# Odd projection in another order of columns, with the recurrent block and the rotary stage between its blocks

## The chip, the cores and the metric

The kernel runs on one core of a Trainium2 chip. The metric is the device time of one execution in microseconds (us). The engines are TensorE (PE in the rows; PEld is its weight load), VectorE (DVE), ScalarE (ACT), GpSimd (POOL) and SyncE (SP). Each runs its own instruction stream in order; semaphores order the streams against each other.

## The reference

One step of a two-layer decoder for a prompt of 512 tokens and 8 sample sequences of 8 tokens, 576 columns in all. The odd layer runs a recurrent block (C) beside an attention that selects keys by an indexer (D); both take their input from one projection, and both outputs go into one projection:

```python
pc, pd = split_cols(h @ o_w_in, [2 * C_W, P_D])          # h = rms_norm(x)
# C: gate_pre, xin = split(pc); causal convolution of width 4 over xin, then
gx = sigmoid(blockwise(x, wx) + bx); ga = sigmoid(blockwise(x, wa) + ba)
log_a = 8 * ga * log_sigmoid(lam);  a = exp(log_a)
mult = sqrt(-expm1(2 * log_a));  mult = where(pos == 0, 1, mult)
h_t = a_t * h_(t-1) + x * gx * mult                      # scan over the tokens
yc = h * gelu(gate_pre)
# D: q, k, v, qi, ki, wi = split(pd); rotary turn of q, k, qi and ki
score = sum over heads of relu(qi . ki) * wi;  attend to the keys of the top-k scores
x = x + concat(yc, yd) @ o_w_out
```

Outputs besides y are, among others, the last states of the convolution (conv) and of the scan (h), and k, v and ki.

## The kernel before

**Projections.** `split_product` computes x @ W in FP32 precision out of three products of rounded parts. The odd projection (`G_OIN`) has 17 blocks of 128 output columns; each is 8 x 3 x 2 = 48 matmuls on TensorE into one of two pairs of PSUM banks (0 to 3). For block c + 2, ACT rounds the weights (`high`, L395) and DVE subtracts to get the low part (`low`, L401); both parts have two slots, so `high` for c + 2 waits until block c is done (`block_done`). DVE then takes block c out of PSUM times the root of the norm (L481, `out_taken`). The loop body of ACT (`loop_high`) waits for block c, converts block c + 2, and then calls `after(it, c)` if there is one; that of DVE (`split_take`) subtracts, takes and calls `after`. Behind block 0 TensorE also sums the squares for the norm (`norm_pe`, L530). `rounds` writes the first four and the last blocks out and loops over the others.

**C.** `c_dve`, `c_act` and `c_pe` start when all 17 blocks are taken (`taken(G_OIN)`). DVE computes the convolution, four tiles of ten operations (L1643, L1650), and a short series for log_sigmoid(lam); TensorE the gates (L1720), ACT their sigmoids (L1699), then a = exp (L1703) and tanh (L1706). DVE makes 1 - a^2 = -2 tanh / (1 - tanh) with a reciprocal (L1674), ACT its square root (L1710), DVE the products (L1676, L1679) and the scans (L1686).

**Rotary stage.** TensorE multiplies by a signed permutation (`d_rope_pe`, L1765 to L1775), GpSimd turns the four tiles of q (`d_rope_pool`, L1797 to L1800) and DVE k, qi and ki (`d_rope_dve`, L1806 to L1817). Behind it TensorE transposes v and others, DVE copies them (L1822 to L1831, `d_ready`), and TensorE starts the scores (L1844).

**The queue of GpSimd** around this is in the order: constants (L2319), wait for `taken(G_OIN)`, late loads (`late_in`: gate weights, states, rotary table), store of conv, store of v, 64 loads of index pages (`index_pages`, L2037, 16 each for sequences 1, 3, 5 and 7), `d_rope_pool`, store of h, and then the loads of the memory and of key and value pages. SyncE loads the pages of the even sequences. Each store adds 16 to `stored`; `STORED["c"]` is the count with conv, v and h, and DVE waits for it ahead of L1822.

## Time and profile before

| | us |
|---|---|
| median of 3 runs (lowest, highest) | 2634.45 (2632.68, 2635.73) |
| profiled execution, its own time | 2629.63 |
| its span in the trace | 2628.0 |
| busy in the span: TensorE / DVE / ACT / GpSimd | 2182.0 / 1139.4 / 555.4 / 195.8 |

All times of rows are from the profiled execution, in us from the start of its span. Busy times say how much an engine worked, not whether it was waited for; the chain of waits says who ended last at each moment.

### The profile page before, as it was taken

The numbers are of one execution on the slowest core, as the hardware profiler recorded it, in microseconds if no ns is written. First come the engines' busy times: TensorE is split into PE (matmuls) and PEld (weight loads), VectorE is DVE, ScalarE is ACT, GpSimd is POOL, SyncE is SP. The second block draws the span as 40 slices with busy tenths as digits, with TensorE's granted clock in tenths as the row PEclk, the third lists the DMA queues.
The fourth block names the chain that finished last, engine by engine and source line by source line (L and its number), as shares of the span: only waits on it lengthen the run. The fifth ranks groups of instructions, "written<-read, shape, count | busy, mean of one in ns | idle before, by whom it ended". The sixth has DMA issues, their size and how long they took to land.

```text
span 2628.0 us, 42440 instructions
## 1 busy us (share of the span) xinstructions
PE 2182.0 (83%) x17560; PEld 1948.6 (74%) x17560; DVE 1139.4 (43%) x1436; ACT 555.4 (21%) x799; POOL 195.8 (7%) x316
## 2 busy tenths in 40 slices
PE   7976399489989999999995284666799899999996
PEld 6974299389759999999994132444487599999995
DVE  3225743631143444422323679996231434444222
ACT  2120222021033222211212131211130322222111
POOL 0000021100000000000002611002300000000000
PEclk9985699799999999999997576787899999999998
DMA  3220000026242222222221302111425322222220
GB/s 132 80 91 2 0 3 4 19 73 233 96 160 73 81 80 80 89 80 80 79 81 51 107 26 68 51 52 55 129 89 196 132 73 72 80 86 84 78 85 39
DMA packets 73218, 208.22 MB, mean 79 GB/s; under 512 B 11328, under 2 KB 34016, under 8 KB 67328
## 3 DMA queue, kind: packets, MB, share of 16 engines
q1 hardware_dynamic: 56208, 143.50, 17.4%
q0 software_dynamic: 13552, 60.76, 6.3%
q10 hardware_dynamic: 3328, 2.10, 0.3%
q8 instruction: 97, 1.59, 0.2%
q14 instruction: 33, 0.27, 0.0%
HBM read 197.65 MB, written 8.67 MB: 79 GB/s over the span
## 4 chain that ended last, share of the span: by engine, by line
PE 73%; DVE 16%; issue 5%; ACT 2%; POOL 2%; POOLq 1%; DMA 1%; DVEq 0%; ACTq 0%; SPq 0%
PE ps L380 39%; PE ps L1592 11%; PE ps L783 5%; PE ps L328 5%; DVE SC L1969 3%; DVE SC L1966 3%; PE ps L530 2%; PE ps L1371 1%; PE ps L1353 1%; PE ps L1297 1%; PE ps L1295 1%; POOLq L2031 1%; DVE SC L1875 1%; DVE SC L1871 1%; PE ps L1844 1%
## 5 line engine op out<-in xcount | busy, mean ns | idle before, releaser
L380 PE MATMUL ps<-split 128*128 128x288 f32 x7632 | 1034.0, 298 | 69.3 <-DVE split L451 39.7
L380 PEld LDWEIGHTS ps<-split 128*128 128x128 f32 x7632 | 1030.6, 191 | 71.8 <-issue 60.1
L401 DVE TENSOR_TENSOR split<-ring,split 128x1024 fp32r<-128x1024 f32 (+1 forms) x191 | 246.7, 1292 | 651.3 <-ACT split L395 651.2
L395 ACT ACTIVATE split<-ring 128x1024 fp32r<-128x1024 f32 (+1 forms) x191 | 211.8, 1112 | 786.7 <-PE ps L380 515.7
L1592 PE MATMUL ps<-hidden_high,split 128*128 128x288 f32 x1408 | 249.3, 300 | 10.8 <-DVE split L401 10.8
L1592 PEld LDWEIGHTS ps<-hidden_high,split 128*128 128x128 f32 x1408 | 210.3, 192 | 11.3 <-issue 11.3
L1592 PE MATMUL ps<-hidden_low,split 128*128 128x288 f32 x704 | 153.2, 299 | 0.0
L328 PE MATMUL ps<-H,ring 128*128 128x288 f32 x512 | 124.9, 406 | 1.0 <-ACT H L339 1.0
L328 PEld LDWEIGHTS ps<-H,ring 128*128 128x128 f32 x512 | 97.1, 190 | 27.9 <-issue 1.2
L1592 PEld LDWEIGHTS ps<-hidden_low,split 128*128 128x128 f32 x704 | 114.9, 192 | 0.0
L1912 PE MATMUL ps<-PJ,SC 64*128 64x128 f32 (+3 forms) x64 | 20.6, 737 | 71.0 <-DVE SC L1979 43.7
L1966 DVE MAX8 SC<-SC 64x8 f32<-64x2056 f32 x32 | 73.2, 2287 | 0.0
L1969 DVE MATCH_REPLACE8 SC<-SC 64x2056 f32<-64x2056 f32 x32 | 72.9, 2278 | 0.0
L783 PE MATMUL ps<-SC 64*64 64x64 f32 x1504 | 62.7, 226 | 2.6 <-ACT SC L987 1.0
L1912 PEld LDWEIGHTS ps<-PJ,SC 64*128 64x128 f32 x64 | 7.3, 276 | 74.7 <-DVE SC L1979 44.3
L783 PEld LDWEIGHTS ps<-SC 64*64 64x64 f32 x1504 | 58.0, 141 | 4.2 <-ACT SC L987 1.3
L1617 DVE TENSOR_TENSOR X<-ps,X 128x576 f32 (+1 forms) x16 | 12.1, 758 | 111.0 <-PE ps L1592 111.0
L1546 ACT ACTIVATE hidden_high<-PM 128x576 f32 (+1 forms) x44 | 30.2, 685 | 135.9 <-DVE PM L1568 135.9
L530 PE MATMUL ps<-PM,ones 128*128 128x288 f32 x224 | 55.6, 406 | 1.6 <-ACT PM L507 1.6
L530 PEld LDWEIGHTS ps<-PM,ones 128*128 128x128 f32 x224 | 42.2, 190 | 13.1 <-ACT PM L507 1.8
L1573 DVE TENSOR_TENSOR hidden_low<-PM,hidden_high 128x576 f32 (+1 forms) x44 | 33.4, 759 | 41.7 <-ACT hidden_high L1546 41.7
L347 DVE TENSOR_TENSOR PJ<-ps,PM 128x576 f32<-128x576 f32 x16 | 12.1, 758 | 89.0 <-PE ps L328 88.9
(418 smaller groups left out, 2431.3 us busy)
## 6 DMA issues: line engine op xcount, KB each, us to landing
ring<-in_w_gu SPq DMA_DIRECT2D x88, 512.0 KB, 3.6
ring<-in_w_d SPq DMA_DIRECT2D x32, 704.0 KB, 4.1
PJ<-in_mk POOLq DMA_DIRECT2D x12, 1024.0 KB, 8.8
ring<-in_w_ein SPq DMA_DIRECT2D x22, 512.0 KB, 3.6
ring<-in_w_oin SPq DMA_DIRECT2D x17, 512.0 KB, 3.6
ring<-in_w_xk SPq DMA_DIRECT2D x16, 512.0 KB, 4.2
SC<-in_mv POOLq DMA_DIRECT2D x8, 1024.0 KB, 12.7
ring<-in_w_xv SPq DMA_DIRECT2D x16, 512.0 KB, 3.9
```

The costliest lines, as they stand in the source:

```text
L328: mm = nc.tensor.matmul(ps[:, 2 * (o % 2) + h, 0:HT], ring[:, b % SLOTS, kt * P:(kt + 1) * P], H[:, kt, h * HT:(h + 1) * HT], start=(kt == ...
L380: mm = nc.tensor.matmul(ps[:, 2 * (o % 2) + h, 0:HT], lhsT[:, c % 2, w], rhs[:, kt, h * HT:(h + 1) * HT], start=(kt == 0 and n == 0), stop ...
L395: nc.scalar.activation(g.w_parts[0][:, c % 2, :], ring[:, b % SLOTS, 0:g.kt * P], ACT.Copy).then_inc(S("w_high"), 1)
L401: nc.vector.tensor_tensor(wl[:, c % 2, :], ring[:, (g.g0 + c) % SLOTS, 0:g.kt * P], wh[:, c % 2, :], ALU.subtract)\
L530: mm = nc.tensor.matmul(ps[:, 4 + h, 0:HT], ones[:, :], SQ[:, k, h * HT:(h + 1) * HT], start=(k == 0), stop=(k == KT - 1))
L783: mm = nc.tensor.matmul(out[r, q, :], lhsT[r, q, :], rhs[r, q, :], start=(n == 0), stop=(n == len(terms) - 1))
L1546: nc.scalar.activation(hidden(HGH, it, c), SGt[:, c // 2 % 2, :], ACT.Copy).then_inc(S("h_high"), 1)
L1573: nc.vector.tensor_tensor(hidden(HGL, it, c), SGt[:, c // 2 % 2, :], hidden(HGH, it, c), ALU.subtract)\
L1592: mm = nc.tensor.matmul(ps[:, 2 * (o % 2) + h, 0:HT], lhsT[:, c % 2, w], rhs[:, t, h * HT:(h + 1) * HT], start=(t == 0 and n == 0), stop=( ...
L1912: mm = nc.tensor.matmul(ps[:, v, 0:w], QG[r, i * P:w], K1[r, 0:w], start=True, stop=True)
L1966: nc.vector.max(T8[0:TS, 0:8], SS).then_inc(S("top"), 1)
L1969: nc.vector.match_replace(SS, T8[0:TS, 0:8], SS, TAKEN).then_inc(S("take"), 1)
```

## The change

The 17 column blocks of the odd projection are computed in another order (`OIN_TILES`): first the input of C (4 tiles), then the one with ki, two of qi, k, four of q, v, and last the four of C's gate. C and the rotary stage are no longer run behind the projection but as pieces between its blocks, by `after(c)` on TensorE, ACT and DVE; TensorE uses banks 4 to 7 for them. What is left of them behind it: the gelu, the product with it, and GpSimd's three operations on q, which stand ahead of the store of v in its queue. The late loads go out ahead of the projection. 1 - a^2 is computed as -tanh (1 + a^2), with a^2 by a Square on ACT. All 17 blocks are written out. States and temporaries get a place of their own (`carry`) or other tiles. `taps_dve` and `lam_dve`, left out below, hold the convolution of one tile and the series in three parts, as they were.

```diff
+OIN_TILES = [4, 5, 6, 7, 16, 14, 15, 12, 8, 9, 10, 11, 13, 0, 1, 2, 3]
...
+            if g is G_OIN:
+                for c in range(g.n):
+                    body(0, c)
+                return
...
+                if after:
+                    after(c)
...
-            return (gate_rinv[:, 0, :], gate_rinv[:, 1, :]) if n in (2, 5) else (RMS, RINV)
+            if n in (2, 5):
+                return gate_rinv[:, 0, :], gate_rinv[:, 1, :]
+            return (H[:, 0, :], H[:, 1, :]) if n == 3 else (RMS, RINV)
...
-            TM1 = H[:, 0:4, :]
-            link(nc.vector.tensor_scalar(TM1, GA, -1.0, 1.0, ALU.mult, ALU.add))
-            link(nc.vector.reciprocal(TM1, TM1))
-            nc.vector.scalar_tensor_tensor(GA, GA, -2.0, TM1, ALU.mult, ALU.mult).then_inc(S("l_logs"), 1)
-            link(nc.vector.tensor_tensor(GX, GX, XC, ALU.mult))
...
+        def turn_dve(dve, dst, src, bank, cos, sin, tmp, link):
+            link(nc.vector.tensor_tensor(two(TMPS[:, tmp, :]), pair(bank), two(ROT[:, sin, :]), ALU.mult))
+            link(nc.vector.tensor_tensor(dst, src, ROT[:, cos, :], ALU.mult))
+            nc.vector.tensor_tensor(dst, dst, TMPS[:, tmp, :], ALU.add).then_inc(S("d_roped"), 1)
+        def oin_dve(dve, link):
+            def take_one(it, c):
+                dve.wait_ge(S("block_done"), G_OIN.g0 + c + 1)
+                nc.vector.tensor_tensor(two(PJ[:, OIN_TILES[c], :]), pair(2 * ((G_OIN.o0 + c) % 2)), two(roots(3)[1]), ALU.mult)\
+                  .then_inc(S("out_taken"), 1)
+            def after(it, c):
+                dve.wait_ge(S("out_taken"), G_OIN.o0 + c + 1)
+                if c == 0:
+                    dve.wait_ge(S("late_in"), 64)
+                if c < 4:
+                    taps_dve(dve, c, link)
+                if c == 4:
+                    nc.vector.tensor_copy(CO[:, :, 0:3], XI[:, :, TP - 3:TP]).then_inc(S("l_conv_out"), 1)
+                    for b in range(NS):
+                        nc.vector.tensor_copy(CO[:, :, 3 + 3 * b:6 + 3 * b], XI[:, :, TP + LS * b + LS - 3:TP + LS * b + LS])\
+                          .then_inc(S("l_conv_out"), 1)
+                if c in (4, 5, 6):
+                    lam_dve(dve, c - 4, link)
+                if c == 10:
+                    dve.wait_ge(S("d_rot"), 1)
+                    turn_dve(dve, K1, K1, 4, 0, 1, 0, link)
+                    turn_dve(dve, QI[:, 0, :], QI[:, 0, :], 6, 2, 3, 1, link)
+                    dve.wait_ge(S("l_sig"), 8)
+                    nc.vector.tensor_tensor(GX, GX, XC, ALU.mult).then_inc(S("l_logs"), 1)
+                if c == 11:
+                    dve.wait_ge(S("d_rot"), 2)
+                    dve.wait_ge(S("d_roped"), 2)
+                    turn_dve(dve, QI[:, 1, :], QI[:, 1, :], 4, 2, 3, 0, link)
+                    nc.vector.tensor_tensor(two(KR), pair(6), two(ROT[:, 2, :]), ALU.mult).then_inc(S("d_roped"), 1)
+                if c == 12:
+                    dve.wait_ge(S("d_rot"), 3)
+                    dve.wait_ge(S("d_roped"), 4)
+                    link(nc.vector.tensor_tensor(two(TMPS[:, 1, :]), pair(4), two(ROT[:, 3, :]), ALU.mult))
+                    nc.vector.tensor_tensor(KR, KR, TMPS[:, 1, :], ALU.add).then_inc(S("d_roped"), 1)
+                    dve.wait_ge(S("l_decay"), 9)
+                    nc.vector.scalar_tensor_tensor(GA, A2, 1.0, GA, ALU.add, ALU.mult).then_inc(S("l_logs"), 1)
+                if c == 14:
+                    dve.wait_ge(S("l_decay"), 10)
+                    link(nc.vector.memset(GA[:, :, 0:1], 1.0))
+                    dve.wait_ge(S("l_logs"), 3)
+                    link(nc.vector.tensor_tensor(GX, GX, GA, ALU.mult))
+                    first = seqs(GX[:, :, TP:T])[:, :, :, 0]
+                    afirst = seqs(CA[:, :, TP:T])[:, :, :, 0]
+                    link(nc.vector.tensor_tensor(LH0, LH0, afirst, ALU.mult))
+                    link(nc.vector.tensor_tensor(first, first, LH0, ALU.add))
+                    link(nc.vector.memset(afirst, 0.0))
+                if c == 15:
+                    for k in range(4):
+                        link(nc.vector.tensor_tensor_scan(XC[:, k, :], CA[:, k, :], GX[:, k, :], 0.0, ALU.mult, ALU.add))
+                    nc.vector.tensor_copy(HO[:, :, 0:1], XC[:, :, TP - 1:TP]).then_inc(S("l_h_out"), 1)
+                    nc.vector.tensor_copy(HO[:, :, 1:9], seqs(XC[:, :, TP:T])[:, :, :, LS - 1]).then_inc(S("l_h_out"), 1)
+            split_take(dve, G_OIN, step=take_one, after=after, first=lambda: rinv_dve(dve, 3, link))
+            dve.wait_ge(S("l_decay"), 11)
+            nc.vector.tensor_tensor(H[:, 0:4, :], XC, GP, ALU.mult).then_inc(S("l_out"), 1)
+        def oin_act(act):
+            def gates(x, n):
+                act.wait_ge(S("l_gates"), 2 * x + n + 1)
+                dst, bias = ((GX, "bx"), (GA, "ba"))[x]
+                for k in range(2):
+                    nc.scalar.activation(two(dst[:, 2 * n + k, :]), pair(4 + 2 * k), ACT.Sigmoid, bias=G(bias, 2 * n + k))\
+                      .then_inc(S("l_sig"), 1)
+            def after(it, c):
+                if c == 4:
+                    act.wait_ge(S("l_logs"), 1)
+                    nc.scalar.activation(LU, LU, ACT.Exp, scale=-1.0).then_inc(S("l_exp"), 1)
+                if 6 <= c < 10:
+                    gates((c - 6) // 2, c % 2)
+                if c == 10:
+                    act.wait_ge(S("l_logs"), 2)
+                    act.wait_ge(S("l_sig"), 8)
+                    for k in range(4):
+                        nc.scalar.activation(CA[:, k, :], GA[:, k, :], ACT.Exp, scale=LS8[:, k:k + 1]).then_inc(S("l_decay"), 1)
+                    act.wait_ge(S("l_decay"), 4)
+                    for k in range(4):
+                        nc.scalar.activation(GA[:, k, :], GA[:, k, :], ACT.Tanh, scale=LS8[:, k:k + 1]).then_inc(S("l_decay"), 1)
+                if c == 11:
+                    nc.scalar.activation(A2, CA, ACT.Square).then_inc(S("l_decay"), 1)
+                if c == 13:
+                    act.wait_ge(S("l_logs"), 4)
+                    nc.scalar.activation(GA, GA, ACT.Sqrt, scale=-1.0).then_inc(S("l_decay"), 1)
+                if c in (13, 14):
+                    n = c - 13
+                    act.wait_ge(S("d_rot"), 4 + n)
+                    nc.scalar.activation(flat(RT[:, 2 * n:2 * n + 2, :]), ps[:, 4:8, 0:HT], ACT.Copy).then_inc(S("q_roped"), 1)
+            scaled_high(act, G_OIN, 3, LD[0]["d"], None, after)
+            taken(G_OIN)(act)
+            nc.scalar.activation(GP, GP, ACT.Gelu_apprx_tanh).then_inc(S("l_decay"), 1)
+        def oin_pe(pe):
+            def turned(*parts):
+                for o, lhsT, src in parts:
+                    for h in range(2):
+                        mm = nc.tensor.matmul(ps[:, o + h, 0:HT], lhsT, src[:, h * HT:(h + 1) * HT], start=True, stop=True)
+                mm.then_inc(S("d_rot"), 1)
+            def gates(x, n):
+                if n == 0 and x == 0:
+                    pe.wait_ge(S("late_in"), 64)
+                pe.wait_ge(S("l_tap"), 18 * (n + 1))
+                if x + n:
+                    pe.wait_ge(S("l_sig"), 4 * x + 2 * n)
+                for k in range(2):
+                    for h in range(2):
+                        mm = nc.tensor.matmul(ps[:, 4 + 2 * k + h, 0:HT], WXA[:, x, 2 * n + k, :], XC[:, 2 * n + k, h * HT:(h + 1) * HT],
+                                              start=True, stop=True)
+                mm.then_inc(S("l_gates"), 1)
+            def after(c):
+                if 5 <= c < 9:
+                    gates((c - 5) // 2, (c - 5) % 2)
+                if c == 9:
+                    pe.wait_ge(S("cst_in"), 32)
+                    pe.wait_ge(S("l_sig"), 8)
+                    turned((4, C("rot64"), K1), (6, C("rot32"), QI[:, 0, :]))
+                if c == 10:
+                    pe.wait_ge(S("d_roped"), 2)
+                    turned((4, C("rot32"), QI[:, 1, :]), (6, C("rep32")[0:32, :], KW[0:32, :]))
+                if c == 11:
+                    pe.wait_ge(S("d_roped"), 4)
+                    turned((4, C("rotrep")[0:32, :], KW[0:32, :]))
+                if c == 12:
+                    pe.wait_ge(S("d_roped"), 5)
+                    turned((4, C("rot64"), Q1[:, 0, :]), (6, C("rot64"), Q1[:, 1, :]))
+                if c == 13:
+                    pe.wait_ge(S("q_roped"), 1)
+                    turned((4, C("rot64"), Q1[:, 2, :]), (6, C("rot64"), Q1[:, 3, :]))
+            split_product(pe, G_OIN, norm=3, after=after)
...
         def d_rope_pe(pe):
-            pe.wait_ge(S("l_sig"), 8)
-            for k in range(4):
-                for h in range(2):
-                    mm = nc.tensor.matmul(ps[:, 2 * k + h, 0:HT], C("rot64"), Q1[:, k, h * HT:(h + 1) * HT], start=True, stop=True)
-            mm.then_inc(S("d_rot"), 1)
-            pe.wait_ge(S("q_roped"), 1)
-            for o, lhsT, src in ((0, C("rot64"), K1), (2, C("rot32"), QI[:, 0, :]), (4, C("rot32"), QI[:, 1, :]),
-                                 (6, C("rep32")[0:32, :], KW[0:32, :])):
-                for h in range(2):
-                    mm = nc.tensor.matmul(ps[:, o + h, 0:HT], lhsT, src[:, h * HT:(h + 1) * HT], start=True, stop=True)
-            mm.then_inc(S("d_rot"), 1)
-            pe.wait_ge(S("d_roped"), 2)
-            for h in range(2):
-                mm = nc.tensor.matmul(ps[:, h, 0:HT], C("rotrep")[0:32, :], KW[0:32, h * HT:(h + 1) * HT], start=True, stop=True)
-            mm.then_inc(S("d_rot"), 1)
+            taken(G_OIN)(pe)
+            pe.wait_ge(S("q_roped"), 2)
...
         def d_rope_pool(pool):
-            pool.wait_ge(S("late_in"), 64)
-            pool.wait_ge(S("q_roped"), 1)
+            pool.wait_ge(S("q_roped"), 2)
             nc.gpsimd.tensor_tensor(Q1, Q1, bc(ROT[:, 0, :], 4), ALU.mult).then_inc(S("q_roped"), 1)
             nc.gpsimd.tensor_tensor(RT, RT, bc(ROT[:, 1, :], 4), ALU.mult).then_inc(S("q_roped"), 1)
-            pool.wait_ge(S("q_roped"), 3)
-            nc.gpsimd.tensor_tensor(Q1, Q1, RT, ALU.add).then_inc(S("d_roped"), 1)
+            pool.wait_ge(S("q_roped"), 4)
+            nc.gpsimd.tensor_tensor(Q1, Q1, RT, ALU.add).then_inc(S("q_roped"), 1)
         def d_rope_dve(dve, link):
...
-            dve.wait_ge(S("d_rot"), 4)
+            dve.wait_ge(S("d_rot"), 6)
             iw = (8 ** -0.5) * (32 ** -0.5)
             dve.wait_ge(S("stored"), STORED["c"])
             t = S("d_ready")
...
+            pool.wait_ge(S("q_roped"), 5)
             head(0)
...
                 pool.dma_start(cst[:, :], a["cst"]).then_inc(S("cst_in"), 16)
-                taken(G_OIN)(pool)
+                for dst, name in ((LCV, "lcv"), (LH0, "lh0"), (WXA, "wxa"), (ROT, "rot")):
+                    pool.dma_start(dst, a[name]).then_inc(S("late_in"), 16)
                 pool.wait_ge(S("cst_in"), 32)
-                for dst, name in ((WXA, "wxa"), (LH0, "lh0"), (LCV, "lcv")):
-                    pool.dma_start(dst, a[name]).then_inc(S("late_in"), 16)
-                pool.dma_start(ROT, a["rot"]).then_inc(S("late_in"), 16)
                 pool.wait_ge(S("l_conv_out"), 1 + NS)
                 pool.dma_start(out["conv"], CO).then_inc(S("stored"), 16)
+                d_rope_pool(pool)
+                taken(G_OIN)(pool)
                 pool.dma_start(out["v"], V1).then_inc(S("stored"), 16)
                 for b in (1, 3, 5, 7):
                     index_pages(pool, b)
-                d_rope_pool(pool)
                 pool.wait_ge(S("l_h_out"), 2)
                 pool.dma_start(out["h"], HO).then_inc(S("stored"), 16)
                 pool.wait_ge(S("l_out"), 1)
...
-                    split_product(pe, G_OIN, norm=3)
-                    c_pe(pe)
-                    pe.wait_ge(S("cst_in"), 32)
+                    oin_pe(pe)
...
-    n["w_oin"] = blocks_of(oin, KT)
+    n["w_oin"] = blocks_of(oin, KT)[OIN_TILES]
```

## Rows read from the trace of the kernel before

**Rows 1.** Chain of waits, 1250 to 1600: start, length, what.

```profile
1287.08 7.76 PE ps L530 x32
1294.84 102.40 PE ps L380 x768
...
1482.49 5.04 POOL PJ L1797
...
1515.29 1.27 PE ps L1844 x4
```

**Rows 2.** Timeline behind the projection: start, length, engine, line, operation.

```profile
1408.23 0.55 POOL L2327 DMA_DIRECT2D out_v<-PJ  x1
...
1497.57 0.58 POOL L2332 DMA_DIRECT2D out_h<-SC  x1
...
1512.09 0.69 DVE L1822 COPY SC<-ps 128x512 f32<-128x512 f32 x1 [2.76 <-PE ps L1789]
```

**Rows 3.** DMA issues: count, KB each, us from issue to landing.

```profile
cst<-in_cst POOLq DMA_DIRECT2D x1, 1448.0 KB, 8.3
...
out_h<-SC POOLq DMA_DIRECT2D x1, 18.0 KB, 3.1
```

**Rows 4.** Timeline of ACT and DVE in the odd projection.

```profile
1320.60 1.06 ACT L395 ACTIVATE split<-ring 128x1024 fp32r<-128x1024 f32 x1 [5.40 <-PE ps L380]
...
1321.69 1.23 DVE L401 TENSOR_TENSOR split<-ring,split 128x1024 fp32r<-128x1024 f32 x1 [4.56 <-ACT split L395]
1322.84 0.75 DVE L481 TENSOR_TENSOR PJ<-ps,PM 128x576 f32 x1
```

**Rows 5.** Timeline of C and the rotary stage.

```profile
1407.30 0.58 DVE L1643 TENSOR_SCALAR PM<-PJ,par 128x576 f32<-128x576 f32 x1
...
1411.26 0.58 DVE L1643 TENSOR_SCALAR PM<-PJ,par 128x576 f32<-128x576 f32 x1
...
1430.09 2.64 ACT L1699 ACTIVATE PM<-ps,par 128x576 f32<-128x576 f32 x4 [3.71 <-PE ps L1720]
...
1441.05 1.28 ACT L1703 ACT_TABLE_LOAD   x1
...
1442.35 2.77 ACT L1703 ACTIVATE SC<-PM,SC 128x576 f32<-128x576 f32 x4
...
1447.83 2.07 ACT L1708 ACTIVATE PJ<-ps 128x2304 f32<-128x2304 f32 x1
...
1449.35 14.55 DVE L1674 RECIPROCAL H<-H 128x2304 f32<-128x2304 f32 x1
...
1466.53 2.12 ACT L1710 ACTIVATE PM<-PM 128x2304 f32<-128x2304 f32 x1 [15.34 <-DVE PM L1675]
...
1469.13 2.56 DVE L1679 TENSOR_TENSOR PM<-PM 128x2304 f32<-128x2304 f32 x1
...
1472.41 5.53 DVE L1686 TENSOR_TENSOR_SCAN PM<-SC,PM 128x576 f32<-128x576 f32 x4
...
1498.62 0.76 DVE L1807 TENSOR_TENSOR PJ<-PJ,H 128x576 f32<-128x576 f32 x1
```

**Rows 6.** Timeline of TensorE: first blocks of projections behind a pause (in brackets).

```profile
836.40 2.11 PE L380 MATMUL ps<-split 128*128 128x288 f32 x12 [3.28 <-DVE split L466]
...
1279.21 7.87 PE L380 MATMUL ps<-split 128*128 128x288 f32 x48 [2.80 <-DVE split L466]
...
2153.45 9.23 PE L380 MATMUL ps<-split 128*128 128x288 f32 x48 [3.28 <-DVE split L466]
```

**Rows 7.** Stretches behind two of the pauses: length, busy, granted clock, DMA share.

```profile
2153.45:2161.45 8.00, 8.00 (x41) 0.64 0.01 2
836.40:844.40 8.00, 7.18 (x49) 1.00 0.01 2
```

**Rows 8.** Two lines of the even layer: ns min/median/max, start of first, last.

```profile
L1077 DVE TENSOR_TENSOR SC<-cst,SC x5: 426/691/1632, 330.2 to 436.5; 128x512 f32<-128x512 f32 x4, 128x256 f32<-128x256 f32 x1
...
L1058 POOL TENSOR_TENSOR SC<-PM,cst x3: 1263/1702/1757, 329.5 to 332.9; 128x512 f32<-128x512 f32 x3
```

More of the change, by code:

```diff
@@ L717, in build @@
         all_banks = ps[:, :, 0:HT]
+        flat = lambda v: v.rearrange("p k (a b) -> p (k a) b", a=2)
         def b_pre_act(act):
@@ L1713, in c_pe @@
[L1713 to L1722 removed]
+        CA = XI
+        A2 = PJ[:, 17:21, :]
@@ L1725, in build @@
+        WXA = PMt[:, 12 * T:12 * T + 1024].rearrange("p (x k n) -> p x k n", x=2, k=4)
+        LH0 = carry[:, 0:32].rearrange("p (k b) -> p k b", k=4)
+        LCV = carry[:, 32:128].rearrange("p (k b j) -> p k b j", k=4, b=NS)
+        CO = carry[:, 128:236].rearrange("p (k n) -> p k n", k=4)
+        HO = carry[:, 236:272].rearrange("p (k n) -> p k n", k=4)
+        LS8, LU, LR, LP = (carry[:, 272 + 4 * i:276 + 4 * i] for i in range(4))
+        TMPS = H[:, 2:4, :]
         ROT = H[:, 4:8, :]
@@ new lines, in lam_dve @@
+        def lam_dve(dve, part, link):
+            o, _ = PCOL["lam"]
+            lam = par[:, o:o + 4]
+            if part == 0:
+                link(nc.vector.tensor_scalar(LU, lam, -1.0, None, ALU.mult))
+                nc.vector.tensor_tensor(LU, LU, lam, ALU.max).then_inc(S("l_logs"), 1)
+            if part == 1:
+                dve.wait_ge(S("l_exp"), 1)
+                link(nc.vector.tensor_scalar(LR, LU, 2.0, None, ALU.add))
+                link(nc.vector.reciprocal(LR, LR))
+                link(nc.vector.tensor_tensor(LU, LU, LR, ALU.mult))
+                link(nc.vector.tensor_tensor(LR, LU, LU, ALU.mult))
+                link(nc.vector.tensor_scalar(LP, LR, 1.0 / 17, 1.0 / 15, ALU.mult, ALU.add))
+                for c in (13, 11, 9):
+                    link(nc.vector.tensor_tensor(LP, LP, LR, ALU.mult))
+                    link(nc.vector.tensor_scalar(LP, LP, 1.0 / c, None, ALU.add))
+            if part == 2:
+                for c in (7, 5, 3, 1):
+                    link(nc.vector.tensor_tensor(LP, LP, LR, ALU.mult))
+                    link(nc.vector.tensor_scalar(LP, LP, 1.0 / c, None, ALU.add))
+                link(nc.vector.scalar_tensor_tensor(LP, LP, 2.0, LU, ALU.mult, ALU.mult))
+                link(nc.vector.tensor_scalar(LR, lam, 0.0, None, ALU.min))
+                link(nc.vector.tensor_tensor(LP, LR, LP, ALU.subtract))
+                nc.vector.tensor_scalar(LS8, LP, 8.0, None, ALU.mult).then_inc(S("l_logs"), 1)
@@ L2435, in _ @@
                     scaled_low(dve, G_OIN, 3)
-                    split_take(dve, G_OIN, PJ, first=lambda: rinv_dve(dve, 3, link))
-                    c_dve(dve, link)
+                    oin_dve(dve, link)
                     dve.wait_ge(S("cst_in"), 32)
```

122 lines of the change are left out of this document (15 added, 107 removed).

## The prediction

> **What bounds the kernel now.** I read the chain of waits first, from the odd projection to the first indexer score. TensorE sets the time up to the last column block, at 6.40 us a block, and then it does not: the chain goes over to GpSimd, through 64 page descriptors and the rotary stage, and comes back to TensorE at 1515.29 [rows 1]. The timeline says why it is GpSimd. It issues the store of v at 1408.23, then its 64 index pages, and only at 1482.49 starts three rotary operations of 5.04 us; the store of h follows at 1497.57 [rows 1, 2]. DVE has one more wait ahead of its copies at 1512.09, on the counter that needs the stores of conv, v **and h** [rows 2]. So the stage that counts reaches from the projection to 1515.29, where the scores start and a continuous chain carries on; what shifts 1515.29 shifts the end. I number the column blocks from 0; block 14 ends at 1294.84 + 14 x 6.40 = 1384.44, which is 130.85 us before 1515.29.
>
> **What is removed.** The reciprocal (14.55 us) and its neighbours [rows 5] are worth nothing by themselves: while DVE works on them GpSimd still has its 64 pages to issue. What counts is that the rotary stage no longer follows the pages and that C no longer follows the projection. But the pages stay where they were: behind the last block's take, and *ahead of the store of h*, for which DVE still waits. I look at both sides of block 14's end.
>
> **Behind block 14 (its end is zero).** ACT converts a weight block (1.06 us) and copies four banks (half of 2.07), so GpSimd's rotary stage starts at 2.2 and, alone, ends after 3 x 5.04 at 17.3 [rows 1, 4, 5]. DVE meanwhile has the product of GX and GA (2.56), which reads two SBUF tiles as GpSimd's operations do. Such pairs exclude each other in the even layer: a DVE product of 0.69 us took 1.63 beside GpSimd, and GpSimd's took 1.70 in place of 1.26 [rows 8]. The Trainium skill (SBUF — State Buffer, Who interferes with whom) states it as a rule: a DVE operation with two SBUF inputs and a GpSimd operation that reads SBUF lock each other out for the whole instruction. These rows bear it out. So the two queues run in series: 17.3, DVE's 2.6, the small carry operations (0.2 each; between 0 and the 0.76 of a full tile), the take of block 15 (0.8), four scans (5.53), copies and the last take (1.0): 27.9 [rows 4, 5]. GpSimd waits for that take, then needs 1482.49 - 1408.23 = 74.3 for v and the pages; the store of h lands 3.1 after its issue; DVE's copies take 1515.29 - 1512.09 = 3.2 [rows 1 to 3]. Sum 108.4 against 130.85: **22.4 us gained**, counted from block 14. Of the other queues, SyncE's pages still start with the last take and serve the sample scores, far behind; the loads that GpSimd issues behind h (memory, key and value pages) now fall 11 us later against the scores, since h goes out 6.3 before them and no longer 17.7, and their readers come after the top-k selection: nothing.
>
> **Ahead of block 14.** Here TensorE gets two things to do. First 34 FP32 matmuls (16 gates, 18 rotary); 32 of the same width took 7.76 us [rows 1], so 8.2. They cost time wherever they are put; behind the projection they had cost none, since GpSimd was the chain. Second, waits: after blocks 6 to 13 TensorE stands in its own queue at a wait for what ACT or DVE can only start when that same block is done, for both wait on the block's counter and convert the next-but-one weight block first. Nothing covers it: the next block's 48 matmuls are queued behind. ACT wakes 0.1 to 0.2 after a block's end (block 4's is 1294.84 + 4 x 6.40 = 1320.44, its conversion starts at 1320.60), and converts in 1.06; DVE then subtracts, and takes the block 1.15 later, so it is free 3.0 after ACT's wake [rows 1, 4].
> After block 6: conversion, a table load of 1.28, two sigmoids (half of 2.64): 3.8. After 7, 8 and 9 the same without the load: 2.5 each. After 10: DVE's 3.0, then six chained operations of 0.76 with 0.03 between them: 7.9. After 11: 3.0 and four of them: 6.3. After 12: 3.0 and two: 4.7. After 13: conversion, load, root (2.12), half a copy (1.04): 5.6 [rows 4, 5]. Sum 35.6.
>
> The taps go between blocks 0 to 3. One tile takes 3.96 us (1407.30 to 1411.26), with subtract and take 5.9, under the 6.40 of a block [rows 4, 5], so I cost them at nothing; if DVE were a tenth slower there, 4 x 0.1. The lambda series hides under blocks 4 to 6. All 17 blocks are written out now, where 4 to 11 were a loop; the sixteen of [rows 1] hold both kinds and run at 6.40 without a gap: nothing. The late loads now follow the constants, which go out before 1279.21 and land in 8.3 for 1448 KB; their own 1.7 MB at that pace are in 9.9 later, by 1297.4. The first tap needs them behind the first take, and that comes after 1294.84, a root and a reciprocal of 14.55 / 4, not before 1299: nothing, and two more us of delay would cost nothing either [rows 1, 3, 5, 6].
>
> **The clock.** Pauses of this length can lower TensorE's granted clock from 2.4 to 1.2 GHz. A first block behind a pause of 2.80 us took 7.87 instead of 6.40. One behind 3.28 took 9.23, and its 8 us were granted 0.64 on the mean; but behind another 3.28 the clock stayed at 1.00 [rows 6, 7]. So a pause costs 0 to 2.8. For the five long ones I take 2.2, toward the upper rows since all are longer than these; for the three of 2.5, just below the shortest row, half of 1.47. Together 13.2, bounds 0 and 8 x 2.8 = 22.4.
>
> **Sum.** 8.2 + 35.6 + 13.2 = 57.0 lost ahead of block 14, 22.4 gained behind it: 34.6 us slower. The profiled execution took 2629.63, so 2664.2; the median of the runs lies 4.8 above it, and the forecast for a median is 2669.
>
> The Trainium skill (ScalarE: Activation LUTs, What ACT_TABLE_LOAD costs) states 2.66 us for every switch, 1.28 of it the load. The trace shows the load at 1441.05 and the exponentials 1.30 later, so no drain follows it here [rows 5]. By the page the two loads on TensorE's path, after blocks 6 and 13, would cost 2 x 1.38 = 2.8 more.
>
> **The rivals.** *The waits are covered, and it is faster.* If ACT and DVE had their results ready when a block ends, only the 8.2 of matmuls would be lost: 14.2 us faster, 2620. It decides below 14.2 us of waits and clock loss together. Against it: ACT's conversion starts just behind the block's end [rows 4], and the new steps stand behind them in the same body. 4 in 100.
> *The clock holds.* Then 21.4 slower, 2656. For it is the one row at full clock; against it the two others of [rows 6]. 12 in 100.
> *GpSimd and DVE overlap.* Then the pages start behind the rotary stage at 17.3 instead of 27.9: 10.6 less, 24.0 slower, 2658. Against it [rows 8]. 8 in 100; together with a clock that holds, 13.4 slower, 2648, 4 in 100.
> *Every pause costs the most.* 43.8 slower, 2678. The pauses are longer than those of the rows. 15 in 100.
> *A switch of table costs its drain.* By a longer wait at the two loads, at most as long again as the load of 1.28: 2.6 more, 2672. 4 in 100, against the 1.30 in [rows 5].
> *Gain and loss cancel.* Should the waits come to some 14 us by being covered in part, there is no change. 3 in 100.
>
> **The numbers.** The forecast has 50 in 100. Two runs of this kernel can be told apart from about 0.2%, some 5 us. Faster 4, within it 3, slower 93 in 100. Every case above but the first, the last and the two savings at once lies between 2650 and 2686, the ends leaving some 6 to 8 us around the cheapest single saving and the dearest case.
>
> **What would show it.** TensorE's waits after eight blocks of the odd projection, about 3.8, 2.5, 2.5, 2.5, 7.9, 6.3, 4.7 and 5.6, for ACT four times, for DVE thrice, then for ACT; the projection, from its first matmul to the end of its last block, near 175 us instead of 118; granted clock of half in the starts of those blocks; GX times GA and the carry operations on DVE at a multiple of their width, beside GpSimd; the pages of GpSimd starting some 30 us behind block 14; and DVE idle for some 75 us until the store of h lands. Wrong would be: pages that do not follow the last take, a copy of DVE that does not wait for h, or TensorE's waits under half of these.

## The result, and the profile after

The median before is 2635.09 us (2632.68 to 2636.59, 4 runs) and after 2680.41 us (2678.88 to 2685.91, 4 runs). The ratio is 1.0177, with a 95% interval from 1.0159 to 1.0194: slower by 45 us, where 2669 was forecast in a range of 2650 to 2686. The profiled execution of the changed kernel took 2680.55, its span 2678.9, so it lies on its median, while that of before lies 5.5 under its own. From profile to profile the loss is 50.9.

The profile of the changed kernel is read as the prediction read the one of before: first the stretch up to the end of block 14, then the one from there to the scores. This is the timeline of TensorE in the projection; it answers to [rows 1] and [rows 6]. The brackets hold the pause ahead of a group and what ended it.

```profile
1278.90 7.90 PE L389 MATMUL ps<-split 128*128 128x288 f32 x48 [2.80 <-DVE split L477]
1286.64 7.92 PE L543 MATMUL ps<-PM,ones 128*128 128x288 f32 x32
1294.18 32.36 PE L389 MATMUL ps<-split 128*128 128x288 f32 x240
1326.37 2.10 PE L1806 MATMUL ps<-PM 128*128 128x288 f32 x8
...
1338.86 3.30 PE L1806 MATMUL ps<-PM 128*128 128x288 f32 x8 [4.00 <-ACT PM L1760]
...
1351.63 2.18 PE L1806 MATMUL ps<-PM 128*128 128x288 f32 x8 [2.58 <-ACT PM L1760]
...
1362.77 3.33 PE L1806 MATMUL ps<-PM 128*128 128x288 f32 x8 [2.58 <-ACT PM L1760]
...
1375.56 2.18 PE L1795 MATMUL ps<-PJ,cst 128*128 128x288 f32 x8 [2.58 <-ACT PM L1760]
...
1391.97 4.50 PE L1795 MATMUL ps<-PJ,cst 128*128 128x288 f32 x8 [7.86 <-DVE PJ L1695]
1396.40 8.79 PE L389 MATMUL ps<-split 128*128 128x288 f32 x48
1411.39 2.28 PE L1795 MATMUL ps<-PJ,cst 32*128 32x288 f32 x4 [6.20 <-DVE PJ L1727]
...
1427.07 4.21 PE L1795 MATMUL ps<-PJ,cst 128*128 128x288 f32 x8 [4.74 <-DVE PJ L1732]
...
1443.70 4.21 PE L1795 MATMUL ps<-PJ,cst 128*128 128x288 f32 x8 [5.68 <-ACT PJ L1785]
```

Three things are to be seen. The eight pauses are there, with the engines behind them that were forecast: 4.00, three of 2.58, 7.86, 6.20, 4.74 and 5.68, together 36.2 us. A group of **four** FP32 matmuls stands as x8: the profile counts two records for each. The norm shows it too: its loop issues 16 matmuls (8 tiles, two halves), and its row reads x32 in 7.92. And the same group of four takes 2.10 behind no pause, but 3.30 to 4.50 behind most of the pauses.

Why, the granted clock shows. These are stretches of TensorE: some 8 us behind a pause of 2.58, 8 us behind the one of 7.86, and blocks 1 to 5, which have none (length; busy times of TensorE, its weight load, DVE, ACT and GpSimd; granted clock; DMA share and GB/s).

```profile
1351.63:1360.20 8.57, 8.56 (x56) 7.90 (x56) 0.52 (x1) 0.00 (x0) 0.00 (x0) 1.00 0.06 23
1391.97:1399.97 8.00, 8.00 (x23) 5.90 (x24) 2.42 (x1) 0.21 (x1) 0.00 (x0) 0.50 0.00 0
1294.18:1326.37 32.19, 32.19 (x242) 32.14 (x241) 28.39 (x61) 6.48 (x7) 0.55 (x1) 1.00 0.22 68
```

Behind the longest pause the clock is at its lower level, 1.2 GHz, for all 8 us (0.50). Behind the eight pauses in order, over 8 to 8.6 us each, the granted clock was 0.79, 1.00, 0.79, 1.00, 0.50, 0.57, 0.70 and 0.67. The chain of waits gives the sum without overlaps: the nine groups of FP32 matmuls (34 of them) take 28.1 us where 34 at full clock take 16.5, and the eight blocks behind the pauses take 57.6 where 8 x 6.40 is 51.2. That is 11.6 + 6.4 = 18.0 us. It is called clock below; some 2 of it is not, since the two groups behind a pause at 1.00 still took 2.18 in that chain against 1.94 behind none, 0.24 more, and there are eight.

Then the stretch behind block 14, which ends at 1454.72 (ACT wakes for it at 1454.82). This is the timeline of GpSimd, DVE and TensorE there; it answers to [rows 2] and to the DVE rows of [rows 5].

```profile
1456.99 5.23 POOL L1885 TENSOR_TENSOR PJ<-PJ,H 128x2304 f32<-128x2304 f32 x1 [131.54 <-ACT PJ L1785]
...
1458.05 6.58 DVE L1739 TENSOR_TENSOR PM<-PM 128x2304 f32<-128x2304 f32 x1
1462.18 7.40 POOL L1886 TENSOR_TENSOR PJ<-PJ,H 128x2304 f32<-128x2304 f32 x1
1464.67 4.99 DVE L1742 TENSOR_TENSOR carry<-carry,PJ 128x32 f32<-128x32 f32 x1
1469.66 5.03 POOL L1888 TENSOR_TENSOR PJ<-PJ 128x2304 f32<-128x2304 f32 x1
1469.69 5.07 DVE L1743 TENSOR_TENSOR PM<-PM,carry 128x32 f32<-128x32 f32 x1
...
1475.77 5.53 DVE L1747 TENSOR_TENSOR_SCAN PM<-PJ,PM 128x576 f32<-128x576 f32 x4
...
1481.52 0.75 DVE L1701 TENSOR_TENSOR PJ<-ps,H 128x576 f32<-128x576 f32 x1
...
1482.56 0.60 POOL L2401 DMA_DIRECT2D out_v<-PJ  x1 [7.87 <-DVE PJ L1701]
...
1556.90 0.57 POOL L2405 DMA_DIRECT2D out_h<-carry  x1
...
1561.73 0.69 DVE L1895 COPY SC<-ps 128x512 f32<-128x512 f32 x1 [73.29 <-DMA out_h<-carry]
...
1564.93 1.22 PE L1917 MATMUL ps<-PJ 32*128 32x256 f32 x4 [77.80 <-DVE SC L1904]
```

GpSimd and DVE take turns. The product of GX and GA, 2.56 before, lasts 6.58; the two carry operations of 32 columns last 4.99 and 5.07, each until the GpSimd operation beside it ends, and GpSimd's second operation lasts 7.40, since DVE's product runs ahead of it. The last take ends at 1482.27, the store of v follows at once, the 64 pages run to 1556.9, and DVE stands 73.29 us for the store of h. The scores start at 1564.93; from block 14's end that is 110.2 us, where before it was 130.85.

To compare runs, one number is used below: the time from the start of block 1 (the group of x240 above) to the first score, called *the stretch*. In the kernel before, block 1 starts a group of sixteen blocks:

```profile
1294.46 102.77 PE L380 MATMUL ps<-split 128*128 128x288 f32 x768
```

Before, the stretch is 1515.29 - 1294.46 = 220.8, after 1564.93 - 1294.18 = 270.8: 49.9 of the 50.9 us lie in it. Ahead of it, where none of the experiments changes anything, block 1 starts anywhere from 1291.25 to 1299.03 in their profiles; so the stretch says more than a difference of two whole profiles.

### The profile page after: what moved, and what is told of

Same layout as the page of the kernel before. It is cut to its first block, busy times and chain, and to the rows that moved or that the text cites. A ratio compares the mean times of both kernels' runs of the same rounds, so it can differ in the third digit from the quotient of the medians.

```text
span 2678.9 us, 42401 instructions
## 1 busy us (share of the span) xinstructions
PE 2191.2 (82%) x17560; PEld 1955.1 (73%) x17560; DVE 1137.1 (42%) x1436; ACT 557.7 (21%) x801; POOL 199.4 (7%) x316
## 4 chain that ended last, share of the span: by engine, by line
PE 72%; DVE 15%; issue 6%; ACT 2%; POOL 1%; POOLq 1%; DMA 1%; DVEq 0%; ACTq 0%; SPq 0%
PE ps L389 38%; PE ps L1605 11%; PE ps L797 5%; PE ps L332 5%; DVE SC L2043 3%; DVE SC L2040 3%; PE ps L543 2%; PE ps L1384 1%; PE ps L1366 1%; PE ps L1310 1%; POOLq L2105 1%; PE ps L1308 1%; DVE SC L1948 1%; ACT split L406 1%; DVE SC L1944 1%
## 5 line engine op out<-in xcount | busy, mean ns | idle before, releaser
L389 PE MATMUL ps<-split 128*128 128x288 f32 x7632 | 1045.2, 300 | 69.4 <-DVE split L462 39.7
L332 PEld LDWEIGHTS ps<-H,ring 128*128 128x128 f32 x512 | 97.1, 190 | 27.9 <-issue 1.2
L1917 PE MATMUL ps<-PJ 32*128 32x256 f32 (+2 forms) x48 | 23.8, 922 | 80.5 <-DVE SC L1904 77.8
L1917 PEld LDWEIGHTS ps<-PJ 32*128 32x128 f32 x48 | 10.1, 306 | 92.7 <-DVE SC L1904 77.9
L1986 PE MATMUL ps<-PJ,SC 64*128 64x128 f32 (+3 forms) x64 | 20.6, 734 | 68.2 <-DVE SC L2053 41.6
L797 PEld LDWEIGHTS ps<-SC 64*64 64x64 f32 x1504 | 56.9, 139 | 4.3 <-ACT SC L1001 1.3
L1986 PEld LDWEIGHTS ps<-PJ,SC 64*128 64x128 f32 x64 | 7.1, 267 | 72.1 <-DVE SC L2053 41.9
```

The costliest lines, as they stand in the source:

```text
L332: mm = nc.tensor.matmul(ps[:, 2 * (o % 2) + h, 0:HT], ring[:, b % SLOTS, kt * P:(kt + 1) * P], H[:, kt, h * HT:(h + 1) * HT], start=(kt == ...
L389: mm = nc.tensor.matmul(ps[:, 2 * (o % 2) + h, 0:HT], lhsT[:, c % 2, w], rhs[:, kt, h * HT:(h + 1) * HT], start=(kt == 0 and n == 0), stop ...
L797: mm = nc.tensor.matmul(out[r, q, :], lhsT[r, q, :], rhs[r, q, :], start=(n == 0), stop=(n == len(terms) - 1))
L1917: nc.tensor.matmul(ps[:, n % 2, 0:(i + 1) * P], QI[r, h // 4, i * P:(i + 1) * P], KR[r, 0:(i + 1) * P], start=True, stop=True).then_inc(S( ...
L1986: mm = nc.tensor.matmul(ps[:, v, 0:w], QG[r, i * P:w], K1[r, 0:w], start=True, stop=True)
```

## The experiments

Ratios are to the kernel before, run beside each. Its medians there were 2629.57 (first four kernels of the table), 2629.84 (next three) and 2629.55 (last two), some 5 us under its 2635.09 in the first comparison; the changed kernel was run in that one alone. So differences to the changed kernel are read from the stretch first and from the medians second.

| kernel | median us | ratio, 95% | stretch us |
|---|---|---|---|
| changed, steps one block earlier | 2622.14 | 0.9970 (0.9960 to 0.9980) | 213.8 |
| changed, products behind the last take | 2667.05 | 1.0144 (1.0123 to 1.0165) | 259.5 |
| changed, h ahead of the pages | 2630.42 | 0.9995 (0.9984 to 1.0006) | 198.7 |
| before, no reciprocal | 2629.51 | 0.9998 (0.9986 to 1.0011) | 221.5 |
| one block earlier, FP32 twice | 2638.12 | 1.0037 (1.0018 to 1.0055) | 228.1 |
| before, pages last | 2614.55 | 0.9943 (0.9923 to 0.9962) | 205.4 |
| one block earlier, pages last | 2555.43 | 0.9726 (0.9702 to 0.9750) | 141.2 |
| changed, h and memory ahead of the pages | 2620.13 | 0.9963 (0.9951 to 0.9975) | 197.5 |
| one block earlier, pages last, products behind | 2555.18 | 0.9713 (0.9699 to 0.9727) | 136.4 |

**Are the waits and the clock the loss?** Every step of ACT and DVE that TensorE waits for is moved one block earlier, to the block in which its input is ready, and DVE's product, carries and scans, for which it does not wait, move along; TensorE's own order is left as it is. The root goes behind the copy of four banks.

```diff
-                if 6 <= c < 10:
-                    gates((c - 6) // 2, c % 2)
+                if 5 <= c < 9:
+                    gates((c - 5) // 2, (c - 5) % 2)
...
-                if c == 10:
+                if c == 9:
                     dve.wait_ge(S("d_rot"), 1)
...
-                if c in (13, 14):
-                    n = c - 13
+                if c in (12, 13):
+                    n = c - 12
...
```

> The changed kernel with every inserted step of ACT and DVE that TensorE waits for called one block earlier, so that it runs beside the next block's matmuls; TensorE's own order is unchanged. Theory (eight waits of 36 us in sum and the clock that they bring down, 18 us): both go, blocks stay at 6.40 us, the 34 FP32 matmuls cost 16.5 us at full clock; the rotary stage of GpSimd starts a block earlier and saves up to 8 more: 54 to 62 us less than the changed kernel, 2618 to 2627. Rival (the FP32 matmuls themselves bring the clock down): waits go, clock stays low, 36 less: 2644. Rival (ACT or DVE have too much work in a block, the waits only move): under 20 less, above 2660.

All eight pauses are gone, a group of four takes 2.10 (one of them 2.29), and the granted clock is 1.00 from the first group to the end of block 15; against the changed kernel the stretch is 270.8 - 213.8 = 56.9 us shorter. Waits and clock are 36.2 + 18.0 = 54.2 of the changed kernel's loss; the rest, some 3 us, comes from behind block 14. The timeline of that kernel also has a new wait (the second row is the stretch from the first group to the end of block 15):

```profile
1326.99 2.10 PE L1807 MATMUL ps<-PM 128*128 128x288 f32 x8
...
1326.99:1409.00 82.01, 81.25 (x550) 76.41 (x548) 46.82 (x58) 31.90 (x33) 12.28 (x2) 1.00 0.17 52
...
1396.86 7.42 DVE L1739 TENSOR_TENSOR PM<-PM 128x2304 f32<-128x2304 f32 x1
...
1404.32 5.02 DVE L1742 TENSOR_TENSOR carry<-carry,PJ 128x32 f32<-128x32 f32 x1
...
1409.37 5.07 DVE L1743 TENSOR_TENSOR PM<-PM,carry 128x32 f32<-128x32 f32 x1
...
1416.70 8.71 PE L389 MATMUL ps<-split 128*128 128x288 f32 x48 [8.47 <-DVE PJ L1701]
```

The turns of DVE and GpSimd now fall between blocks 14 and 16. The take of block 14 stands behind them in DVE's queue, and block 16 waits 8.47 us for the banks that it frees, and then takes 8.71 itself. What was DVE's delay alone in the changed kernel has here become a wait of TensorE as well.

**What does an FP32 matmul cost?** In the kernel with the steps one block earlier each of the 34 is issued twice; the second of a pair writes the same values again.

```diff
-                for o, lhsT, src in parts:
+                for o, lhsT, src in parts * 2:
...
-                for k in range(2):
+                for k in (0, 1, 0, 1):
```

> The changed kernel with the steps of ACT and DVE one block earlier, and each of the 34 inserted FP32 matmuls issued twice into the same bank. It measures the term that the prediction put at 8.2 us. Theory (a matmul of FP32 stands in the trace as two records, so it costs 0.485 us and not 0.243): 16.5 us more than the kernel with the same steps once, the waits staying away. Rival (0.243 each, the rest of the loss is clock): 8.2 more.

The timeline of that kernel has, for the group that took 2.10:

```profile
1324.19 4.04 PE L1807 MATMUL ps<-PM 128*128 128x288 f32 x16
```

Four more matmuls cost 1.94 us, 0.485 each; 34 make 16.5. The ratio rose by 0.0067 x 2630 = 17.6 us, the medians by 16.0, the stretch by 14.3, since the wait of block 16 fell from 8.47 to 6.39 (16.5 - 2.1 = 14.4). The 8.2 us of the prediction fall. The Trainium skill (FP8 and Floating Point Precision, TensorE Precision Notes) states that true FP32 takes four passes through the array; 4 x 288 columns at 2.4 GHz give 0.48, an estimate from that page, and the trace agrees with its 0.485.

**Is it GpSimd that makes DVE slow?** In the changed kernel DVE's product, its carries and its scans are moved behind the last take, so that they do not run beside GpSimd's rotary operations.

```diff
-                if c == 14:
-                    dve.wait_ge(S("l_decay"), 10)
...
             split_take(dve, G_OIN, step=take_one, after=after, first=lambda: rinv_dve(dve, 3, link))
+            dve.wait_ge(S("l_decay"), 10)
```

> The changed kernel with DVE's products of GX and GA, the carry operations and the scans moved from blocks 14 and 15 behind the last take. Theory (GpSimd and DVE exclude each other there, and GpSimd's pages wait for the last take, which stands behind DVE's chain): the last take comes some 13 us behind block 14, the pages start when the rotary operations end, 17 us behind block 14 and no longer 29: 10 to 13 us less, 2667 to 2670. The products still meet GpSimd's last operations, which costs DVE but not the pages. Rival (the two engines were only slow, not excluded): the rotary operations keep their 5.2, 7.4 and 5.0 us and the time changes by under 4 us.

The timeline of that kernel, GpSimd, then DVE:

```profile
1456.57 5.24 POOL L1883 TENSOR_TENSOR PJ<-PJ,H 128x2304 f32<-128x2304 f32 x1 [134.07 <-ACT PJ L1783]
...
1461.78 5.15 POOL L1884 TENSOR_TENSOR PJ<-PJ,H 128x2304 f32<-128x2304 f32 x1
1467.00 5.07 POOL L1886 TENSOR_TENSOR PJ<-PJ 128x2304 f32<-128x2304 f32 x1
...
1468.12 6.37 DVE L1739 TENSOR_TENSOR PM<-PM 128x2304 f32<-128x2304 f32 x1
...
1472.01 0.60 POOL L2399 DMA_DIRECT2D out_v<-PJ  x1
...
1474.52 0.22 DVE L1742 TENSOR_TENSOR carry<-carry,PJ 128x32 f32<-128x32 f32 x1
```

The three rotary operations run back to back, v and the pages follow them at once, and the carry operation takes 0.22 instead of 4.99. Only the product, which still meets the last rotary operation, is long. The stretch shrinks by 11.2 us, the median by 13.4 (by the two ratios it would be 8.7). In the changed kernel each of these DVE operations with two SBUF inputs, started beside a running GpSimd operation, ended only behind it, whatever its own size: 6.58 for the product of 2.56, 4.99 and 5.07 for the carries of 0.22. The rule of the Trainium skill that the prediction weighed (SBUF — State Buffer, Who interferes with whom), by which such a pair lock each other out for a whole instruction, holds here at both sizes.

**Where do 50 us of a shorter queue go?** Only the store of h is put ahead of the 64 pages.

```diff
-                for b in (1, 3, 5, 7):
-                    index_pages(pool, b)
                 pool.wait_ge(S("l_h_out"), 2)
                 pool.dma_start(out["h"], HO).then_inc(S("stored"), 16)
+                for b in (1, 3, 5, 7):
+                    index_pages(pool, b)
```

> The changed kernel with the store of h moved ahead of the 64 index pages in GpSimd's queue. Theory (DVE waits for the store of h, which stands behind the pages): the first score starts about 73 us earlier, some 10 us behind the last take and no longer 83; the pages still end some 75 us behind the take and the memory load stands behind them, so that a part may be given back later: 2607 to 2635 us in all. Rival (something else holds the scores back, the pages themselves or the transposes): score start and time stay, 2680.

The wait of DVE for h is gone and the stretch is 72.1 us shorter, but the median fell by 50 only. The timeline of that kernel names what took back the other 22 (the last row is DVE's copy of the sample sequences' scores, ahead of the choice of their keys):

```profile
1497.73 1.22 PE L1917 MATMUL ps<-PJ 32*128 32x256 f32 x4 [4.46 <-DVE SC L1904]
...
1563.23 0.57 POOL L2407 DMA_DIRECT2D PM<-in_mem  x1
...
1572.36 6.46 PE L1284 MATMUL ps<-PJ,ones 128*128 128x256 f32 x16 [48.15 <-ACT PJ L1277]
...
1612.37 2.29 DVE L2201 COPY SC<-ps 64x2048 f32<-64x2048 f32 x1 [21.51 <-PE ps L2181]
```

The load of the memory is issued behind the pages, and TensorE stands 48.15 us ahead of the norm of the memory. It computes the scores of the sample sequences behind that norm, and DVE waits 21.51 us for them; in the changed kernel DVE makes the same copy without a wait. That is the 22. To see whether that load is the cause, it was put ahead of the pages too:

```diff
                 pool.dma_start(out["h"], HO).then_inc(S("stored"), 16)
+                pool.wait_ge(S("l_out"), 1)
+                pool.dma_start(MR, a["mem"]).then_inc(S("mem_in"), 16)
                 for b in (1, 3, 5, 7):
                     index_pages(pool, b)
-                pool.wait_ge(S("l_out"), 1)
-                pool.dma_start(MR, a["mem"]).then_inc(S("mem_in"), 16)
```

> The changed kernel with the store of h and the load of the memory ahead of the 64 index pages. With only h ahead, the scores started some 72 us sooner than in the changed kernel but the end came only 50 sooner; TensorE stood 48.15 us ahead of the norm of the memory (L1284), whose load was issued behind the pages. Theory (the load of the memory gave back those 17 to 22 us): the wait at L1284 shrinks to under 5 us and some 17 of the 22 come back, 2609 to 2617. Rival (something else behind the scores takes them, such as the pages themselves): no change against h alone, 2626 to 2634.

Neither was met. The wait at the memory's norm did shrink to 2.49, as expected, but of the 22 us only about 10 came back (2630.42 to 2620.13). The trace of that kernel shows what kept the rest: TensorE and DVE in the scores of the sample sequences, then two stretches of TensorE ahead of and behind its pause there.

```profile
1562.46 1.97 PE L2174 MATMUL ps<-SC 32*64 32x512 f32 x4 [20.03 <-issue]
...
1594.20 2.29 DVE L2201 COPY SC<-ps 64x2048 f32<-64x2048 f32 x1 [11.15 <-PE ps L2181]
...
1525.81:1542.40 16.59, 16.59 (x58) 3.80 (x58) 14.85 (x48) 5.13 (x10) 7.18 (x15) 1.00 0.13 30
...
1562.46:1570.46 8.00, 8.00 (x17) 1.54 (x18) 7.11 (x24) 1.19 (x2) 0.59 (x2) 0.50 0.42 117
```

L2174 belongs to the scores of the sample sequences. Half of them are done by 1542.4; the other half needs the last of GpSimd's pages, which goes out at 1560.55, so that TensorE stands 20.0 us. Behind that pause the clock is at its lower level (0.50, and 0.51 from 1570.46 to 1594.16), and the second half takes 31.7 us, where the run with h alone, at 1.00, needed 33.6 for both. DVE's wait for these scores is 11.15 in place of 21.51, and these 10.4 are what came back. The clock decides here: at 16.6 to 17 us the second half would have ended near 1580 (an estimate from these rows), ahead of 1583.05, when DVE began to wait. The pause alone would thus have been covered by DVE's own work. This is read from the trace; no run here takes the pause away. From the start of block 1 to DVE's copy it is 363.7 us in the changed kernel, 313.3 with h ahead and 301.9 with both: 50.3 and 61.8 less, as the medians have it (50.0 and 60.3). Moving the pages ahead of the projection was not tried, since their tiles lie in the memory of the projection's split operands.

**Is the reciprocal worth anything?** The kernel before, with 1 - a^2 = -tanh (1 + a^2), a^2 by a Square on ACT, and nothing else of the change.

```diff
-            link(nc.vector.tensor_scalar(TM1, GA, -1.0, 1.0, ALU.mult, ALU.add))
-            link(nc.vector.reciprocal(TM1, TM1))
-            nc.vector.scalar_tensor_tensor(GA, GA, -2.0, TM1, ALU.mult, ALU.mult).then_inc(S("l_logs"), 1)
+            nc.vector.scalar_tensor_tensor(GA, TM1, 1.0, GA, ALU.add, ALU.mult).then_inc(S("l_logs"), 1)
...
+            nc.scalar.activation(H[:, 0:4, :], CA, ACT.Square).then_inc(S("l_decay"), 1)
...
```

> The kernel before with 1 - a^2 from -tanh (1 + a^2), a^2 by a Square on ACT, and nothing else of the change. Theory (GpSimd's pages end behind C, so C has slack): C ends some 13 us earlier, the first score where it was, 2635 within 0.2%. Rival (the reciprocal is on the path): 13 us less, 2622.

No difference (2629.51 against 2629.57; stretch 221.5 against 220.8): 14.55 us of DVE's work cost nothing there, since GpSimd's 64 pages and rotary stage end later.

**What was the queue worth before?** The kernel before, with GpSimd's rotary stage, the store of h and the load of the memory ahead of its pages and nothing else changed. Then the order of the run above, h and memory ahead of the pages, for the kernel with the steps one block earlier.

```diff
                 pool.dma_start(out["v"], V1).then_inc(S("stored"), 16)
-                for b in (1, 3, 5, 7):
-                    index_pages(pool, b)
                 d_rope_pool(pool)
...
                 pool.dma_start(MR, a["mem"]).then_inc(S("mem_in"), 16)
+                for b in (1, 3, 5, 7):
+                    index_pages(pool, b)
```

> The kernel before with GpSimd's queue alone reordered: rotary operations, store of h and memory load ahead of the 64 index pages. Nothing between the blocks. Theory (the order in GpSimd's queue sets the start of the scores): the rotary operations run beside C and the scores wait for C and DVE's turns, 11 to 17 us earlier than before; the pages end later, at about 1557, and the index scores of the samples need them: 2618 to 2630. Rival (only the interleaving helps, C is as long as the pages): within 4 us of 2635.

> The changed kernel with the inserted steps of ACT and DVE one block earlier, and with the store of h and the memory load ahead of the index pages. Theory (the two losses add up, waits ahead of block 14 and pages behind it): first score some 10 us behind the last take, near 1440 from the start of the span and 75 us earlier than in the kernel before; later stages then wait for pages and give back up to 25: 2560 to 2590. Rival (the pages bound the later stages whatever stands ahead of them): no better than the two alone, above 2600.

The first came out at 2614.55, 15 us under before, a little better than expected. With the pages out of the way its chain of waits runs through C itself, and the reciprocal is now in it:

```profile
1449.69 14.56 DVE H L1674
...
1500.25 1.27 PE ps L1844 x4
```

The second came out at 2555.43, below the 2560 to 2590 that were expected: 74 us under the kernel before beside it, and under the changed kernel by more still. Its timeline around the last block:

```profile
1413.91 9.12 PE L389 MATMUL ps<-split 128*128 128x288 f32 x48 [8.46 <-DVE PJ L1701]
...
1424.80 0.54 POOL L2404 DMA_DIRECT2D out_h<-carry  x1
...
1433.19 1.22 PE L1918 MATMUL ps<-PJ 32*128 32x256 f32 x4 [6.34 <-DVE SC L1905]
```

The wait of block 16 is still there, and so is the clock behind the pause in the sample scores (19.94 us, then 0.50 over 8 us). In the last kernel DVE's product, carries and scans were moved behind the last take besides, with the edit shown above for the changed kernel.

> The kernel with the steps one block earlier and h and memory ahead of the pages, and with DVE's product, carries and scans behind the last take. There TensorE stood 8.46 us ahead of block 16, because DVE's product and its two carries ran at GpSimd's length (7.43, 5.03 and 5.07). Theory (those three are excluded by GpSimd, and block 16 waits for the take behind them): the wait goes, the last take comes some 10 us sooner, the carries take 0.2 each, but scans and product now stand behind the last take, some 9 us; h goes out 3 to 5 us sooner, and the time is 3 to 6 us under that kernel's 2555, so 2549 to 2553. Rival (block 16 waits for something else): the wait stays, and with the scans behind it the time is 6 to 9 us longer, 2561 to 2565.

The timeline of that kernel:

```profile
1405.72 4.95 DVE L412 TENSOR_TENSOR split<-ring,split 128x1024 fp32r<-128x1024 f32 x1 [6.43 <-ACT split L406]
...
1411.48 6.62 PE L389 MATMUL ps<-split 128*128 128x288 f32 x48 [0.65 <-DVE PJ L1701]
```

The wait shrank from 8.46 to 0.65, so its cause was named rightly, and the stretch by 4.8; but the time, 2555.18, is that of the kernel without this edit, not the 2549 to 2553 that were expected. From block 1 to DVE's copy of the sample scores the 4.8 are still there (238.4 against 233.5). Behind that copy the two profiles differ by 3.3 the other way (1020.1 and 1023.4 to the end), and with four and five runs of 2552.2 to 2559.97 and 2552.08 to 2557.35 it stays open whether the gain is lost or only not seen.

## Why the prediction was right, point by point

**Direction and bound.** The chain still goes through GpSimd's pages and DVE's wait for h; moving C and the rotary stage saved little behind block 14 and cost more ahead of it. By the prediction's own terms:

| term | forecast us | measured us |
|---|---|---|
| 34 FP32 matmuls on the path | 8.2 | 16.5 |
| eight waits | 35.6 | 36.2 |
| clock behind them | 13.2 | 18.0 |
| gain behind block 14 | 22.4 | 20.6 |
| net loss | 34.6 | 50.1 |

The measured terms add to 50.1, and the stretch grew by 49.9. The forecast for a profiled execution was 2664.2 against 2680.55, for the median 2669 against 2680.41. All four terms missed to the same side, by 15.5 in all. That the result still lies in the range is in part luck: its upper part was made for the rival of dear pauses, and it was used up by the price of the matmuls. And the 4.8 by which the median of before lies above its profiled execution were added to the forecast, but do not show in the changed kernel, where the two agree.

**The step that was mis-sized** is "34 FP32 matmuls (16 gates, 18 rotary); 32 of the same width took 7.76 us [rows 1], so 8.2". The x32 of that row counts records, not matmuls of the program; 16 matmuls took 7.76. Issuing the 34 twice showed 0.485 us each. With that price alone the forecast would have been 2677. The projection, from its first matmul to the end of its last block, took 188.3 us (1278.90 to 1467.18) where 175 were forecast; most of the 13 is this term.

**The waits** were right one by one (3.8, 2.5, 2.5, 2.5, 7.9, 6.3, 4.7, 5.6 against 4.00, 2.58, 2.58, 2.58, 7.86, 6.20, 4.74, 5.68), and so was their cause: with the steps one block earlier they are gone. The two table loads cost their 1.28 and nothing behind, as the trace of before had it. In the chain of waits of the changed kernel the sigmoids start 1.29 after the load does; the 2.66 us that the Trainium skill (ScalarE: Activation LUTs, What ACT_TABLE_LOAD costs) states for a switch are not in the trace.

```profile
1336.05 1.28 ACT L1760
1337.34 1.38 ACT PM L1760 x2
...
1556.90 4.71 DMA out_h<-carry
```

**The clock** cost 18.0, between the value taken and the bound of 22.4; the forecast of half clock held over 8 us for the longest pause alone, and behind two pauses of 2.58 the clock did not fall. The rival "every pause costs the most" gave 2678, near the result, but not by its mechanism: two of the eight groups behind a pause took 2.18, hardly more than the 2.10 of one behind none. "The clock holds" and "the waits are covered" fall by the same rows.

**Three sums of the prediction** do not come out as written: its eight waits as listed add to 35.8 and not 35.6, its terms up to the last take to 27.6 and not 27.9, and a clock that holds together with engines that overlap gives 34.6 - 13.2 - 10.6 = 10.8 slower, 2645, and not 13.4 and 2648. None moves the forecast by more than 0.3, or the range.

**Behind block 14** the sum was 108.4 and the trace has 110.2. The last take ended 27.6 behind the block (27.9 forecast), because DVE and GpSimd do exclude each other, only in another order than the sum had it: the product ran between GpSimd's first and second operation, and the carries each waited for one. The rival in which they overlap fell with the run that keeps them apart. The difference is the store of h, which landed 4.7 after its issue (last row above) and not 3.1.

**What cost nothing** as forecast: the taps between blocks 0 and 3 (blocks 1 to 5 run 240 matmuls in 32.36 with no pause), the late loads, the blocks written out, and the missing reciprocal.

## What to carry to other kernels

Work moved into the gaps of a bound engine's stream must have its results ready a whole block before that engine asks for them: here asking in the same block made 54 us of waits and lowered clock, and the same pieces one block earlier made none of them (but one new wait of 8.47, for banks that DVE freed late). Look in the queue behind the moved work for what others wait for: putting one store and one load ahead of 64 pages took another 67 us off the kernel with the steps one block earlier (2622.14 to 2555.43). A pause that another engine's work would cover can still cost by the clock behind it, as the scores of the sample sequences show. And compare a row's count with the loop that issues it before dividing by it.

## What was not expected of the hardware

- One FP32 matmul of 288 columns stands as two records and takes 0.485 us at the granted clock 1.00, against 6.40 / 48 = 0.133 for one of the rounded parts.
- The same pause of 2.58 us was followed by a group of 2.18 or of 3.2 to 3.4, and which of the three was long changed from run to run: in the changed kernel the second, in the run with the products behind the first and the third. Behind the pauses of 4.0 to 8.5 us in the odd projection the groups and blocks were longer in every profile that has such pauses (3.30 to 4.50 for a group of four against 2.10). Behind the one of 7.86 the clock was at half for 8 us; behind 20.0 us in the sample scores it was at half for the 31.7 us up to their end, but in the run with the steps one block earlier (19.94) for some 16 of 24.5.
- A DVE operation of 0.22 us can last 5.07 beside GpSimd, and a subtract of DVE, 1.23 alone, lasted 4.95 in the last kernel.
